# Block transposes and moves for the second attention's probabilities and half its queries, and for four earlier turns, in a two-block layer kernel

## The edit

The probabilities of the second attention are now turned by one block transpose of VectorE for a pair of heads, and moved by 16 DMAs; the product with the values comes one period of six steps later, at the beginning of the next pair. Half of the second attention's queries go the same way, the other half stays on TensorE. The joined changes do the same to both operands of the convolution branch, the first attention's queries and keys, and the GLA output. The last turn of a residual product's panel is taken one step later, and a few steps of the state space model and of the small gate projection are spaced otherwise. ScalarE's copies of probabilities and half of its copies of queries and keys, and VectorE's other half, go with the transposes. The moves are numbered in the order of `BLOCKS`, and each has its place among the weight loads (`blocks_in`).

```diff
@@ -288,12 +287,32 @@
...
+        for name, at, slots in (("cu", R + 80 * K, self.YH), ("b_gate", R + 84 * K, self.YL)):
+            for p in range(2):
+                self.BLOCKS.append(sb(f"{name}_blocks{p}", [P, TT * PANEL], at + 8 * K * p)[:, :])
+                self.PARTS.append((None, slots[:, 4 * p:4 * p + 4, :].bitcast(F32)))
+        self.BLOCKS[1:3], self.PARTS[1:3] = self.BLOCKS[2:0:-1], self.PARTS[2:0:-1]
+        for name, at, slots in (("q", R, self.QT), ("k", R + 8 * K, self.KT)):
+            for p in range(2):
+                at = at + 4 * K * p if (name, p) != ("k", 1) else R + 80 * K
+                self.BLOCKS.append(sb(f"{name}_blocks{p}", [P, TT * PANEL], at)[:, :])
+                self.PARTS.append((None, slots[:, 4 * p:4 * p + 4, :]))
+        for p in range(2):
+            self.BLOCKS.append(self.TA[:, p, 0:BW])
+            self.PARTS.append(part(self.GHI, self.GLO, p))
         turned("mixed_blocks", self.MH, self.ML, (R, R + 4 * K, R + 8 * K))
...
+        self.PARTS.append((None, self.QT2[:, 0:4, :]))
+        probabilities = sb("probability_blocks", [P, 2 * 3 * P], R + 34 * K)
+        for p in range(PAIRS):
+            self.BLOCKS.append(probabilities[:, :])
+            self.PARTS.append((None, self.PT2[:, :, :].rearrange("p b n -> p (b n)").rearrange("p (k n) -> p k n", n=S)))
         turned("out2_blocks", self.XH, self.XL, (R + 56 * K, R + 60 * K, R + 64 * K))
...
@@ -379,8 +398,13 @@
         sp.dma_start(m.X[:, :, 3 * PANEL:D], x[:, :, 3 * PANEL:D]).then_inc(ev["loaded_x_load4"], 16)
         plan = self.plan
         turned = [pan for _, pan in plan.merge[2][0:3]] + plan.out1[0:3] + [up for _, up in plan.ffn1]
-        turned += plan.down1[0:3] + plan.out2[0:3] + [up for _, up in plan.ffn2]
-        blocks_in = {pan.chunk0 + len(pan.chunks) + 5: n for n, pan in enumerate(turned)}
+        turned += plan.down1[0:3] + plan.q2[0:1]
+        late = plan.out2[0:3] + [up for _, up in plan.ffn2]
+        blocks_in = {plan.qkv[0].chunk0 + 6 + 3 * n: n for n in range(8)}
+        blocks_in |= {plan.merge[0][2][0].chunk0 + 8 + 3 * n: 8 + n for n in range(2)}
+        blocks_in |= {pan.chunk0 + len(pan.chunks) + 5: 10 + n for n, pan in enumerate(turned)}
+        blocks_in |= {plan.gate_attn[0].chunk0 + 10 + 3 * p: PAIR0 + p for p in range(PAIRS)}
+        blocks_in |= {pan.chunk0 + len(pan.chunks) + 5: PAIR0 + PAIRS + n for n, pan in enumerate(late)}
         for c, (pan, k0, nk) in enumerate(plan.chunks):
             if c >= 2:
                 self.load_chunk(c, pan, k0, nk)
...
@@ -400,6 +424,12 @@
     def move_blocks(self, n):
         self.sp.wait_ge(self.ev["blocks_turned"], n + 1)
         blocks = self.m.BLOCKS[n].rearrange("p (c j q) -> p j c q", j=4, q=32)
+        if n:
+            self.sp.wait_ge(self.ev["loaded_blocks"], 16 * 16 * n)
+        if n == 4:
+            self.sp.wait_ge(self.ev["adown_done"], 1)
+        if PAIR0 < n < PAIR0 + PAIRS:
+            self.sp.wait_ge(self.ev.attention[1]["multiplied"], n - PAIR0)
         low = self.m.PARTS[n][1].bitcast(F32).rearrange("r k (t i q) -> r i (k t) q", t=TT, i=4)
...
@@ -573,11 +603,11 @@
             self.panel(pan, X, side)
             if p == 1:
                 side.finish()
-        side = Side(self.conv_branch(), self.a_down())
+        side = Side(self.a_down())
         for pan in plan.qkv:
             self.panel(pan, X, side)
...
 
-    def conv_branch(self):
-        pe, ev, m = self.pe, self.ev, self.m
-        yield
-        yield
-        for pan in self.plan.bcu:
-            for t in range(TT):
-                pe.wait_ge(*pan.evac[t])
-        pe.wait_ge(ev["cu_ready"], 2)
-        for kp in range(4):
-            i0, i1 = (2 * kp) % 4, (2 * kp + 1) % 4
-            b0, b1 = self.bank(i0), self.bank(i1)
-            for k in range(2):
-                for t in range(TT):
-                    o = slice(k * S + t * P, k * S + (t + 1) * P)
-                    f = (2 * kp + k) * P
-                    self.tr(b0[:, o], m.TA[:, t, BW + f:BW + f + P])
-                    inst = self.tr(b1[:, o], m.TA[:, t, f:f + P])
-            inst.then_inc(ev["conv_turned"])
-            self.free(i0, "conv_y", kp + 1)
-            self.free(i1, "bgate_copied", kp + 1)
...
-        for pan in self.plan.qkv:
+        pe.wait_ge(ev["loaded_blocks"], 16 * 16 * 8)
+        for pan in self.plan.qkv[4:]:
             for t in range(TT):
                 pe.wait_ge(*pan.evac[t])
-        for first in (0, BW):
-            for kp in range(4):
-                ps = self.bank(kp)
-                self.four(ps, lambda k, t: m.TB[:, t, first + k * P:first + (k + 1) * P],
-                          2 * kp).then_inc(ev["qk_turned"])
-                n = (2 if first else 0) + kp // 2 + 1
-                self.free(kp, "qkT_dve" if kp % 2 else "qkT_act", n)
-                if kp % 2:
-                    yield
-                    yield
-        pe.wait_ge(ev["qkT_act"], 4)
...
             pe.wait_ge(ev["state_ready"], h + 1)
+            outs = [b3[:, 0:256], self.bank(2)[:, 0:256]]
             for t in range(TT):
-                o = b3[:, t * 256:(t + 1) * 256]
-                pe.matmul(o, m.AT[:, t, :], TOK[:, t, hv], start=True, stop=True)
-                for n in (2 * t, 2 * t + 1):
-                    if n:
-                        r = slice(64 * (n % 2), 64 * (n % 2) + 64)
-                        inst = pe.matmul(o[r, :], m.QIN[:, 64 * n:64 * n + 64], m.ST[:, n - 1, :],
-                                         start=False, stop=True, skip_group_check=True)
+                pe.matmul(outs[t], m.AT[:, t, :], TOK[:, t, hv], start=True, stop=True)
+            for n in (1, 2, 3):
+                r = slice(64 * (n % 2), 64 * (n % 2) + 64)
+                inst = pe.matmul(outs[n // 2][r, :], m.QIN[:, 64 * n:64 * n + 64], m.ST[:, n - 1, :],
+                                 start=False, stop=True, skip_group_check=True)
             inst.then_inc(ev["gla_out"])
+            self.free(2, "og_ready", h + 1)
             self.free(3, "og_ready", h + 1)
             yield
-        pe.wait_ge(ev["og_ready"], GH)
-        yield from self.turn(lambda k, t: TOK[:, t, 1024 + k * P:1024 + (k + 1) * P], 8)
 
     def ssm_setup(self):
...
+        yield
 
     def attention2(self):
         pe, ev, m = self.pe, self.ev, self.m
         for pan in (*self.plan.q2, self.plan.kv2):
             for t in range(TT):
                 pe.wait_ge(*pan.evac[t])
-        for kp in range(4):
+        for kp in (2, 3):
             self.four(self.bank(kp), lambda k, t: m.TOK2[:, t, k * P:(k + 1) * P], 2 * kp).then_inc(ev["q2_turned"])
             self.free(kp, "q2T", kp + 1)
...
@@ -1083,19 +1079,9 @@
                 pe.matmul(ps[:, P:3 * P], q[:, P:S], k[:, 0:S], start=True, stop=True).then_inc(ev["scored"])
                 self.side_free[h % 2] = (ev["biased"], h + 1)
 
-        def turn_probabilities(h):
-            b = h % 2
-            pr = m.PR2[:, b, :]
-            ps = self.bank(2 + b)
-            pe.wait_ge(ev["normed"], h // 2 + 1)
-            self.tr(ps[:, 0:P], pr[:, 1:P + 1])
-            self.tr(ps[:, P:2 * P], pr[:, P + 1:2 * P + 1])
-            self.tr(ps[:, 2 * P:3 * P], pr[:, 2 * P + 1:3 * P + 1]).then_inc(ev["prob_turned"])
-            self.side_free[2 + b] = (ev["probT"], h + 1)
-
         def pair_out(p):
             ps = self.bank(2)
-            pe.wait_ge(ev["probT"], 2 * p + 2)
+            pe.wait_ge(self.ev["loaded_blocks"], 16 * 16 * (PAIR0 + p + 1))
             heads = [(slice(DH2 * b, DH2 * (b + 1)), m.PT2[:, b, :], *values(2 * p + b)) for b in range(2)]
             for r, pt, v0, _ in heads:
                 pe.matmul(ps[r, 0:S], v0, pt[:, 0:S], start=True, stop=True)
@@ -1105,20 +1091,14 @@
             self.side_free[2] = (ev["outT_lo"], p + 1)
 
         for p in range(-1, PAIRS):
-            if p >= 0:
-                turn_probabilities(2 * p)
-                turn_probabilities(2 * p + 1)
+            if p > 0:
+                pair_out(p - 1)
             if p + 1 < PAIRS:
                 pair_scores(p + 1)
-            if p >= 0:
+            for _ in range(6 if p >= 0 else 4):
                 yield
-                yield
-            yield
-            if p >= 0:
-                pair_out(p)
-            yield
-            yield
-            yield
+        pair_out(PAIRS - 1)
+        yield
 
     def glu_turned(self):
         yield
...
@@ -1681,13 +1654,6 @@
                 inst = act.activation(pr, pr, ACT.Exp, bias=m.NM[:, b, t:t + 1], accum_out=m.RSUM[:, b, t:t + 1])
             inst.then_inc(ev["exped"])
 
-        def copy_probabilities(h):
-            b = h % 2
-            act.wait_ge(ev["prob_turned"], h + 1)
-            if h >= 2:
-                act.wait_ge(ev["multiplied"], h // 2)
-            act.activation(m.PT2[:, b, :], m.SIDE[:, 2 + b, 0:3 * P], ACT.Copy).then_inc(ev["probT"])
-
...
@@ -2082,34 +2054,47 @@
```

(143 more changed lines are left out.)

79 lines of the change are left out of this document (34 added, 45 removed).

## What the kernel has to compute

```python
# first block
proj = rms_norm(x, norm1_w) @ w_in
q_a, k_a, v_a, q_g, k_g, v_g, r_g, a_down, b_gate, c_gate, u_conv, merge = split(proj)
o_a = softmax(q_a @ k_a.T / sqrt(128) - alibi, causal) @ v_a      # 8 heads of 128
o_g = rms(gla(q_g, k_g, v_g, log_a)) * gla_norm_w * silu(r_g)     # 4 heads of 256 values
y_c = b_gate * short_conv(c_gate * u_conv, conv_w)                # 1024 channels, 3 taps
mixed = g0 * (o_a @ w_br_attn) + g1 * (o_g @ w_br_gla) + g2 * (y_c @ w_br_conv)
x = x + mixed @ w_out
x = x + (silu(h2 @ w_ffn_gate) * (h2 @ w_ffn_up)) @ w_ffn_down
# second block
q, k, v, u, gate_attn, gate_ssm = split(rms_norm(x, attn_norm_g) @ w_in_2 + b_in_2)
s = where(band, q @ k.T / 8 - slope * dist, -1e30)                # 16 heads of 64, window 128
m = max(max(s), sink)
p = exp(s - m) / (sum(exp(s - m)) + exp(sink - m))
attn = p @ v
merged = sigmoid(gate_attn) * (attn @ w_branch_attn) + sigmoid(gate_ssm) * (ssm @ w_branch_ssm)
x = x + merged @ w_out_2
x = x + (val * gelu(conv(gate))) @ w_down_2
out = rms_norm(x, final_norm_g)
```

## Where the time went without the edit

| | us |
|---|---|
| median of 3 runs | 2849.28 (2849.18 to 2849.41) |
| profiled execution | 2848.9 |
| its span | 2847.6 |
| TensorE busy | 2833.6 (100%) |
| VectorE busy | 1679.1 (59%) |
| ScalarE busy | 1316.8 (46%) |
| GpSimd busy | 189.5 (7%) |

### One profiled run, no edit

The page is one execution under the profiler, slowest core; times in us unless marked ns, Lnnn a source line. Parts: engine busy times, 40 slices in busy tenths (PEclk is TensorE's granted clock), DMA queues, the critical chain, the costliest instruction groups (busy, mean ns, idle before and its releaser), DMA issues.

```text
span 2847.6 us, 32263 instructions
## 1 busy us (share of the span) xinstructions
PE 2833.6 (100%) x13112; PEld 2330.3 (82%) x13112; DVE 1679.1 (59%) x1839; ACT 1316.8 (46%) x1589; POOL 189.5 (7%) x221
## 2 busy tenths in 40 slices
PE   9999999999999999999999999999999999999998
PEld 8878887788888888888888888777888888888886
DVE  5464555555566555555585557665766676676444
ACT  5444445444445444444454455444554444444443
POOL 0000000000000000000000019920100000000000
PEclk9999999999999999999999999999999999999999
DMA  7545455455666566666666655554677888787563
GB/s 259 195 170 192 163 178 168 156 194 189 207 201 203 188 226 204 196 217 202 204 201 218 199 180 194 171 182 156 197 231 237 252 261 258 243 260 236 194 201 133
DMA packets 437338, 577.62 MB, mean 203 GB/s; under 512 B 167045, under 2 KB 169873, under 8 KB 437190
## 3 DMA queue, kind: packets, MB, share of 16 engines
q1 hardware_dynamic: 415488, 546.38, 58.4%
q10 hardware_dynamic: 21702, 29.18, 3.5%
HBM read 544.09 MB, written 2.10 MB: 192 GB/s over the span
## 4 chain that ended last, share of the span: by engine, by line
PE 99%; DVE 1%; ACT 0%; issue 0%; POOL 0%; ACTq 0%; POOLq 0%
PE panels L651 32%; PE panels L653 32%; PE panels L652 32%; PE side L675 1%; DVE weights_lo L1845 0%; PE side L1101 0%; PE side L937 0%; PE side L1014 0%; PE side L933 0%; PE side L922 0%; ACT weights_hi L1240 0%; PE side L801 0%; PE side L664 0%; DVE x L2017 0%; PE side L1083 0%; PE side L818 0%
## 5 line engine op out<-in xcount | busy, mean ns | idle before, releaser
L1845 DVE TENSOR_TENSOR weights_lo<-weights,weights_hi 128x1024 fp32r<-128x1024 f32 (+1 forms) x1032 | 1249.5, 1218 | 1057.4 <-ACT weights_hi L1240 1054.6
L1240 ACT ACTIVATE weights_hi<-weights 128x1024 fp32r<-128x1024 f32 (+1 forms) x1032 | 1065.0, 1036 | 1252.9 <-PE panels L653 1218.5
L651 PE MATMUL panels<-weights_hi,xT_hi 128*128 128x512 f32 (+1 forms) x2748 | 1073.6, 391 | 0.1
L652 PE MATMUL panels<-weights_lo,xT_hi 128*128 128x512 f32 (+1 forms) x2752 | 1068.0, 388 | 0.0
L653 PE MATMUL panels<-weights_hi,xT_lo 128*128 128x512 f32 (+1 forms) x2752 | 1067.9, 388 | 0.0
L651 PEld LDWEIGHTS panels<-weights_hi,xT_hi 128*128 128x128 f32 x2748 | 516.0, 188 | 114.1 <-issue 8.3
L653 PEld LDWEIGHTS panels<-weights_hi,xT_lo 128*128 128x128 f32 x2752 | 516.6, 188 | 107.4
L652 PEld LDWEIGHTS panels<-weights_lo,xT_hi 128*128 128x128 f32 x2752 | 516.8, 188 | 104.3 <-issue 0.2
L651 PE MATMUL panels<-weights_hi,hiddenT_hi 128*128 128x512 f32 x704 | 274.5, 390 | 0.0
L653 PE MATMUL panels<-weights_hi,hiddenT_lo 128*128 128x512 f32 x704 | 273.9, 389 | 0.0
L652 PE MATMUL panels<-weights_lo,hiddenT_hi 128*128 128x512 f32 x704 | 273.9, 389 | 0.0
(11 more groups left out here) (359 smaller groups left out, 1827.5 us busy)
## 6 DMA issues: line engine op xcount, KB each, us to landing
weights<-in_w_in SPq DMA_DIRECT2D x162, 1024.0 KB, 4.9
weights<-in_w_up SPq DMA_DIRECT2D x88, 1024.0 KB, 6.8
weights<-in_w_ffn_gate SPq DMA_DIRECT2D x44, 1024.0 KB, 5.1
weights<-in_w_ffn_up SPq DMA_DIRECT2D x44, 1024.0 KB, 5.4
weights<-in_w_out SPq DMA_DIRECT2D x32, 1024.0 KB, 5.4
weights<-in_w_ffn_down SPq DMA_DIRECT2D x32, 1024.0 KB, 5.1
weights<-in_w_down SPq DMA_DIRECT2D x32, 1024.0 KB, 5.0
weights<-in_w_ffn_down SPq DMA_DIRECT2D x16, 768.0 KB, 5.1
```

Source lines behind the costliest of these rows:

```text
L651: pe.matmul(acc, a, wh, start=k0 + k == 0, stop=False)
L652: pe.matmul(acc, a, wl, start=False, stop=False)
L1240: self.act.activation(self.m.HI[:, g % PIECES, 0:n], raw, ACT.Copy).then_inc(self.ev["hi_split"])
L1845: self.dve.tensor_tensor(m.LO[:, ring, 0:n], raw, m.HI[:, ring, 0:n].bitcast(F32), ALU.subtract).then_inc(self.ev["lo_split"])
```

## Forecast, written ahead of the run

TensorE was taken to bound the kernel wherever the change acts: 2849.3 us less 14.8 us for 136 transposes, plus 1.0 us for late moves, gives 2835.5 us, range 2832.5 to 2841 us.

## Timing with the edit

Run time went down by 0.74%.

| | before | after |
|---|---|---|
| median, us | 2849.23 | 2828.31 (2827.96 to 2828.43, 4 runs) |
| span of the profiled execution, us | 2847.6 | 2827.2 |
| TensorE busy, us | 2833.6 | 2813.4 |
| VectorE busy, us | 1679.1 | 1698.5 |
| ScalarE busy, us | 1316.8 | 1307.4 |

The kernel is 20.9 us faster; the ratio is 0.9926, with a 95% interval of 0.9909 to 0.9943. The forecast was 2835.5 us, with a range from 2832.5 to 2841 us. The way was right and the size too small: the forecast took 13.8 us off, and 20.9 us came off.

The account below looks back on a forecast made before the run.

Parts of the forecast that it names:

- 1.0 us for late moves: Whole kernel: 1 us taken for short waits on moves that land late, added to the forecast time.
- TensorE bounds the kernel, so its time comes off the end: Second attention: TensorE busy all 140.00 us, VectorE 97.49 us; work off TensorE comes off the end without new waits.
- 136 transposes are 14.8 us: Both attentions, convolution branch, GLA output: 136 transposes of 128x128 leave TensorE, 0.109 to 0.110 us each, 14.8 us.
- The moves and VectorE's added work fit beside the chain: Second attention: a move and three loads take 13.9 us of the queue against 19.15 us; VectorE has 42.5 us free.
- The other products stay as they are: TensorE's matmuls of panels, scores and values were claimed to stay unchanged, with no term in the sum.

## Review

### Why the direction was right and the size was too small

The change made the kernel 20.9 us faster, 2849.2 to 2828.3 us. The main cause is the removal of 136 transposes from TensorE, which is busy from end to end: with the transposes away and the rest of TensorE's work grouped as before the kernel took 2835.0 us, 14.2 us less. The other 6.7 us come from how the remaining side work (all of TensorE's work beside the large panel products) is grouped and ordered: with that regrouping alone, and all transposes kept, the kernel took 2844.2 us, 5.0 us less, and joining each pair of heads' product with the values to the scores of a later pair gave 0.27 us in each of six periods, 1.6 us. 14.2 + 5.0 + 1.6 = 20.8 us. The forecast was 13.8 us: 14.8 us for the transposes, less 1.0 us for late moves, and nothing for the regrouping.

- **TensorE bounds the kernel, so its time comes off the end.** Right. The 20.2 us that its busy time fell are the 20.4 us of the span.
- **136 transposes are 14.8 us.** Right within 0.6 us: 14.2 us with them alone away. Six in a pair took 0.66 us of the chain before, and the pair's period fell by 0.68 us, from 19.15 to 18.47 us, with the same other products in it. With the transposes alone away TensorE also waits 0.7 us for low parts of weights, and in the full change 0.6 us for a tile; both stand behind a wait of VectorE for the attention sinks to land.
- **The moves and VectorE's added work fit beside the chain.** Right. SyncE's queue needs 10.3 us to issue a move of a pair's probabilities against a period of 18.2 us, VectorE does 107.8 us in 140 us against 97.5 us before, and TensorE waits for no move. The 1.0 us that the forecast set aside for late moves was not needed.
- **The other products stay as they are.** This step failed. They stay in number and size, but not in their grouping and order, which the forecast took for free of charge: a term of 0 us where 6.7 us were measured. TensorE leaves the stream of panels for a burst of side work 85 times before and 60 times after. Twelve of these bursts went with the transposes; 13 were joined to others, all of products that use only 64 or 32 of the 128 rows or columns of TensorE's array. Cutting one such burst, the small gate projection's, into eight cost 2.1 us, 0.30 us for each of seven cuts. From the traces it is 0.34 us: four bursts of 1.09 us against one of 3.68 us, each with 0.11 us more until the second product behind it. Seven joined bursts at 0.34 us, and the pairs' six at 0.27 us, are 4.0 us. With 1.2 us for the order of the GLA products and 1.0 us for the last turns, both below, that makes 6.2 of the 6.7 us measured; 0.5 us stay unassigned.
- **What such a cut costs** is not the leaving of the panels as such, but the change between products that use the whole array, as the panels do, and narrower ones. Before the change eight transposes (128x128) in a burst of their own took 0.87 us of the chain, and six within a longer burst 0.66 us, 0.11 us each in both, and the panel's product behind the eight took its usual 0.23 us. Behind a burst of narrower products it took 0.43 us. With 0.15 us at the change to the narrower products, that is 0.35 us for the way there and back. So the bursts that held only transposes gave back their transposes and nothing more. No run cut or joined bursts of whole-array products; this part is read from the traces.
- **The order of the GLA products** saves 0.35 us for each of four heads by the trace; with the old order back the kernel took 1.2 us more. Products that use all 128 columns and such that use 64 had alternated; now each kind stands together, with one change to the narrower kind and one back fewer. The Trainium skill's page "TensorEngine Tiling (Array Packing)", section "Key Properties", says that changing the tiling mode drains TensorE. The trace agrees in that the change to the narrower kind cost 0.15 us and the one back 0.20 us; that it is a drain the runs cannot show.
- **The last turns of the two output projections** now come one step later. Before, TensorE stood idle for 0.3 us there, waiting for `x`, and from the last product ahead of the burst of eight transposes to the first behind it 1.54 us passed; after, it is 1.03 us, 0.5 us less in each of two places. It was in view before the change as a wait of TensorE for `x`, twice 0.3 us, and the forecast did not book it.

A price for one kind of product that is read in one place did not carry over exactly: six idle transposes put between the values' products and the scores cost 0.127 us each, 6.1 us for 48, where the ones removed had cost 0.11 us right behind the panels. The same change of the used part of the array explains it by the trace: six took 0.80 us there and 0.66 us behind the panels.

### What to carry to other kernels

Where one engine is busy from end to end, read the cost of a kind of work from the start of the last product ahead of the burst to the second product behind it, not from the rows of the kind alone. Count how often the products change between the whole array and a part of it, and price a change that moves work into other steps by the changes that it adds or saves as well as by what it removes; in this kernel bursts of whole-array products cost nothing for being apart. Where products of different shapes alternate within a burst, put those of one shape together, and look at where each accumulation begins before they share a bank.

### What the runs showed of the hardware that was not expected

- A burst of side products that use 64 or 32 rows or columns of the array cost about 0.35 us in addition to the work in it: 0.15 us at its first product and 0.20 us at the panel's product behind it, in the chain of waits; on the whole kernel seven more such bursts cost 0.30 us each. Bursts of 128x128 transposes and the first attention's products, 128*128 too, cost nothing extra: the panel's product behind them took its usual 0.23 us.
- Four products in four groups of 32 columns take 0.43 us together, and two of them take as long: 16 bursts of two cost 8.5 us where 8 bursts of four cost 2.1 us.
- A transpose of 128x128 in f32 cost 0.11 us of TensorE's time in a row of six or eight, though its own row in the trace reads 272 ns. The Trainium skill's page "TensorE: Matmul & The Clock Gate", section "Part 4: PE-mode transpose", gives about 275 ns for one in bf16 in one kernel's context; this trace has the same duration for one in f32, and shows the cost in a row to be less than half of it.
- In the kernel after, sixteen DMAs that place a pair's blocks (768 columns) took 10.3 to 11.4 us of the queue, and 16 for 1,024 columns 10.4 to 13.3 us, all between weight loads, and TensorE waited for no weights there.
